# Reordering the norms of a ten-stage network kernel: high halves first, squares after them, the sum on VectorE

## The chip, the cores and the metric

The kernel runs on one core of one Trainium2 chip. The metric is the device time of one execution in microseconds (us). TensorE is called PE below, VectorE DVE, ScalarE ACT, GpSimd POOL and SyncE SP, as in the profile. A queue is the order in which one engine's instructions stand; every engine works its own queue in order and waits on semaphores for the others.

## The reference

A sequence of 512 tokens with 1024 features goes through a first block of two layers (each a feed-forward, a mixer, a feed-forward) and a second block (three branches and a feed-forward). Every part starts with an RMS norm:

```python
def rms_norm(x, w):
    xf = x.astype(jnp.float32)
    y = xf * lax.rsqrt(jnp.mean(xf * xf, axis=-1, keepdims=True) + NORM_EPS)
    return (y * w.astype(jnp.float32)).astype(x.dtype)

def swiglu_ffn(x, w_gate, w_up, w_down):
    return (jax.nn.silu(x @ w_gate) * (x @ w_up)) @ w_down
...
    for l in range(DEPTH):
        x = x + 0.5 * swiglu_ffn(rms_norm(x, ffn1_norm_w[l]), ffn1_w_gate[l], ffn1_w_up[l], ffn1_w_down[l])
        x = x + hybrid_mixer(rms_norm(x, mix_norm_w[l]), l, w_in[l], w_out[l], ...)
        x = x + 0.5 * swiglu_ffn(rms_norm(x, ffn2_norm_w[l]), ffn2_w_gate[l], ffn2_w_up[l], ffn2_w_down[l])
```

## The kernel before

**Layout.** The stream x is kept transposed in `x_T`, in 8 chunks of 128 features (partitions) by 512 tokens. Every fp32 product is made of three passes: operands are split into a high half (fp32r) and the rest, and PE multiplies high by high, low by high and high by low. `h_hi` is the high half of x times the norm's gain, made by ACT; `h_lo` is the rest, made by DVE in `h_rest`. A weight tile is 1024 x 128 numbers. SP loads it (`w_raw`), ACT makes `w_hi` (line 171), POOL makes `w_lo` (line 179). There are 4 slots for tiles; a slot's high half can be overwritten when PE has used the tile before it. The product of one tile with all of x is 24 matmuls (8 chunks, 3 passes, `column_product`, line 541; line 1295 in the mixer).

**The norm is split.** The factor rstd, one number for each token, is not applied to x. PE multiplies the weights by the unscaled h, and DVE multiplies by rstd when it takes a product out of PSUM. So PE can start on a part's first tile as soon as `h_hi` and `h_lo` of the chunks are there, and rstd is due only at the first eviction. To get rstd, ACT squares the 8 chunks (line 372), POOL adds them up (`sum_squares`, line 383, 7 adds into `acc`), PE sums over partitions with a matmul by ones (`sum_on`, line 407), ACT takes the root (`root_on`, line 417) and DVE the reciprocal (`invert_on`, line 426). The mixer and the first branch of the second block (called the LRU branch) also turn rstd into columns on PE (`turn_on`, line 412).

**Where PE meets the sum.** `sum_on` stands in PE's queue behind the part's first tile, and what follows in that queue waits with it. Only two feed-forwards have it behind two tiles (`late_sum`): the very first and the last.

**The end of a part.** The last product of a part (`rows_product`) finishes its 8 banks of PSUM one after another, 6 matmuls each (line 567 in a feed-forward, line 1510 in the mixer). DVE adds each bank to `x_T` (lines 605, 1990) and makes the low half of the chunk before it. Six norms are made at such an end: layer by layer feed-forward to mixer, mixer to feed-forward, feed-forward to the next part. I number them N1 to N6: N1 and N4 lead into the two mixers, N2, N3 and N5 into feed-forwards, N6 into the LRU branch. Two more norms, at the very start (`load_x`) and after the second block's branches (`post_norm`), already have all highs first, squares after, and the adds on DVE; the change doesn't touch them.

Of the kernel before, what the change touches and what calls it, by code (L numbers as in the profile page):

```python
# [8 lines left out]
ACT = mybir.ActivationFunctionType  # L9
ALU = mybir.AluOpType  # L10
# [6 lines left out]
KD = D // P  # L17
# [190 lines left out]
N_TILES = len(TILES)  # L208
# [152 lines left out]
    return a.sb("sq", [P, 2, SEQ]), a.sb("acc", [P, SEQ])  # L361


def squares_and_highs(c, act, g, scratch, summed_by_pe=False):

    sq, acc = scratch
    xb, ab = c.x_done.n, c.added.n
    for m in range(KD):
        act.wait_ge(c.x_done.sem, xb + m + 1)
        if m >= 3:  # L370
            act.wait_ge(c.added.sem, ab + m - 2 + summed_by_pe)
        act.activation(acc[:, :] if m == 0 else sq[:, m % 2, :], c.x_T[:, m, :], ACT.Square).then_inc(c.squared.sem, 1)
        act.activation(c.h_hi[:, m, :], c.x_T[:, m, :], ACT.Copy, scale=c.gains[:, g, m:m + 1]).then_inc(c.h_high.sem, 1)


def sum_squares(c, pool, scratch):
    sq, acc = scratch
    qb = c.squared.n
    for m in range(1, KD):
        pool.wait_ge(c.squared.sem, qb + m + 1)  # L380
        if m > 1:
            pool.drain()
        pool.tensor_tensor(acc[:, :], acc[:, :], sq[:, m % 2, :], ALU.add).then_inc(c.added.sem, 1)


def h_rest(c, dve, g, m):
    dve.wait_ge(c.h_high.sem, c.h_high.n + m + 1)
    dve.scalar_tensor_tensor(out=c.h_lo[:, m, :], in0=c.x_T[:, m, :], scalar=c.gains[:, g, m:m + 1],  # L388
                             in1=c.h_hi[:, m, :].bitcast(F32), op0=ALU.mult, op1=ALU.subtract).then_inc(c.h_low.sem, 1)
# [191 lines left out]
def rows_into_x(c, t0, n, hi, lo, ready, order, free, scale, g, scratch):  # L581

    w = c.w
    rows_product(c, t0, n, hi, lo, ready, order, free)

    @c.on.sync
    def _(sp):
        w.load_to(sp, t0 + n + SLOTS - 1)

    @c.on.scalar  # L590
    def _(act):
        for j in range(n - 1):
            w.high_to(act, t0 + j + 3)
        squares_and_highs(c, act, g, scratch)

    @c.on.gpsimd
    def _(pool):
        w.low_to(pool, t0 + n + 1)
        sum_squares(c, pool, scratch)

    @c.on.vector
    def _(dve):
        for m in range(KD):
            bank_closed(c, dve, t0 + n - 1, m)
            dve.scalar_tensor_tensor(out=c.x_T[:, m, :], in0=c.ps[:, m, :], scalar=scale, in1=c.x_T[:, m, :],  # L605
                                     op0=ALU.mult, op1=ALU.add).then_inc(c.x_done.sem, 1)
            if m:
                h_rest(c, dve, g, m - 1)
        h_rest(c, dve, g, KD - 1)

    c.closed.n += KD - 1
    normed(c)
# [14 lines left out]
        w.row(weight, k)  # L627


def ffn(nc, c, acc, scale, g, finish=None, turns=None, late_sum=False):  # L630

    w = c.w
    a = c.arena
    t0 = w.take(3 * KF)
    with a.scope():
        a_hi, a_lo = a.sb("a_hi", [P, KF, SEQ], F32R), a.sb("a_lo", [P, KF, SEQ], F32R)
        both = a.sb("both", [P, 4, SEQ])
        gt, up = both[:, 0:2, :], both[:, 2:4, :]  # L640
        sum_on, turn_on, root_on, columns_on, invert_on, done = finish_norm(c, acc, False)
        gb, ub, ob, pb, hb, lb = (x.n for x in (c.gate_out, c.up_out, c.opened, c.product, c.a_high, c.a_low))

        @c.on.sync
        def _(sp):
            w.load_to(sp, t0 + 2 * KF + SLOTS - 1)

        @c.on.gpsimd
        def _(pool):
            w.low_to(pool, t0 + 2 * KF + 2)  # L650

        @c.on.tensor
        def _(pe):
            for i in range(KF):
                p = i % 2
                if i >= 2:
                    pe.wait_ge(c.gate_out.sem, gb + i - 1)
                w.used_by(column_product(c, pe, t0 + 2 * i, c.ps[:, p, :], i == 0), t0 + 2 * i)
                if i == 0 and not late_sum:
                    sum_on(pe)  # L660
                if i >= 2:
                    pe.wait_ge(c.up_out.sem, ub + i - 1)
                w.used_by(column_product(c, pe, t0 + 2 * i + 1, c.ps[:, 2 + p, :]), t0 + 2 * i + 1)
                if i == 0 and late_sum:
                    sum_on(pe)
                if turns is not None and 1 <= i <= KD:
                    turns[0](pe, i - 1)

        @c.on.scalar
        def _(act):  # L670
            def high(i):
                act.wait_ge(c.product.sem, pb + i + 1)
                act.activation(a_hi[:, i, :], up[:, i % 2, :], ACT.Copy).then_inc(c.a_high.sem, 1)  # L673

            for i in range(KF):
                w.high_to(act, t0 + 2 * i + 3)
                if i == 0:
                    root_on(act)
                if i >= 1:
                    high(i - 1)  # L680
                act.wait_ge(c.gate_out.sem, gb + i + 1)
                act.activation(gt[:, i % 2, :], gt[:, i % 2, :], ACT.Silu).then_inc(c.opened.sem, 1)  # L682
                w.high_to(act, t0 + 2 * i + 4)
                if turns is not None and 2 <= i <= KD + 1:
                    turns[1](act, i - 2)
            high(KF - 1)

        @c.on.vector
        def _(dve):
            def multiply(i):  # L690
                dve.wait_ge(c.opened.sem, ob + i + 1)
                dve.drain()
                dve.tensor_tensor(up[:, i % 2, :], up[:, i % 2, :], gt[:, i % 2, :], ALU.mult).then_inc(c.product.sem, 1)  # L693

            def low(i):
                dve.wait_ge(c.a_high.sem, hb + i + 1)
                if i == KF - 2:
                    dve.wait_ge(c.rows_written.sem, c.rows_written.n)
                dve.tensor_tensor(a_lo[:, i, :], up[:, i % 2, :], a_hi[:, i, :].bitcast(F32), ALU.subtract)\
                    .then_inc(c.a_low.sem, 1)  # L700

            for i in range(KF):
                p = i % 2
                if i == 0:
                    invert_on(dve)
                if i >= 1:
                    multiply(i - 1)
                w.wait_used(dve, t0 + 2 * i)
                dve.tensor_tensor(gt[:, p, :], c.ps[:, p, :], c.rstd[:, :], ALU.mult).then_inc(c.gate_out.sem, 1)  # L709
                if i >= 1:  # L710
                    low(i - 1)
                w.wait_used(dve, t0 + 2 * i + 1)
                dve.tensor_tensor(up[:, p, :], c.ps[:, 2 + p, :], c.rstd[:, :], ALU.mult).then_inc(c.up_out.sem, 1)  # L713
            multiply(KF - 1)
            low(KF - 1)

        done()
        for x in (c.gate_out, c.up_out, c.opened, c.product, c.a_high, c.a_low):
            x.n += KF

        def ready(pe, j):
            pe.wait_ge(c.a_low.sem, lb + j + 1)

        def free(pe, m):
            if m in (0, 1):
                pe.wait_ge(c.gate_out.sem, gb + KF - 1 + m)
            elif m in (2, 3):
                pe.wait_ge(c.up_out.sem, ub + KF - 3 + m)

        args = (t0 + 2 * KF, KF, a_hi, a_lo, ready, (4, 5, 6, 7, 0, 2, 1, 3), free)  # L730
        scratch = both[:, 0:2, :], both[:, 2, :]
        if finish is None:
            rows_into_x(c, *args, scale, g, scratch)
        else:
            finish(args, scratch)
    return scratch[1]
# [460 lines left out]
def first_mixer(nc, c, p, acc, layer, scratch):  # L1197


    w = c.w  # L1200
    m = FirstMixer(nc, c.work, c.end)
# [61 lines left out]
    def _(pool):  # L1263
# [5 lines left out]
        for i, (r, n) in enumerate(((64, 8), (0, 4))):  # L1269
# [4 lines left out]
            pool.tensor_tensor(m.halves[r + 32:r + 32 + n, :], m.x72[r:r + n, :], m.halves[r:r + n, :].bitcast(F32), ALU.subtract)\  # L1274
                .then_inc(c.s_low.sem, 1)
            pool.drain()
        w.low_to(pool, t0 + N_TILES + KD + 1)
        sum_squares(c, pool, (m.scratch[0], m.scratch[1]))

    @c.on.tensor  # L1280
    def _(pe):
# [273 lines left out]
    def _(act):  # L1555
# [88 lines left out]
        for d in range(N_TILES + 1):  # L1644
# [35 lines left out]
            if d in (12, 13):  # L1680
                i = d - 12
# [46 lines left out]
        for j in range(1, KD):  # L1728
            w.high_to(act, t0 + N_TILES + j + 2)
        w.high_to(act, t0 + N_TILES + KD + 1)  # L1730
        squares_and_highs(c, act, 3 * layer + 2, m.scratch)

    @c.on.vector
    def _(dve):
# [253 lines left out]
        for b in range(KD):  # L1988
            bank_closed(c, dve, t0 + N_TILES + KD - 1, b)
            dve.tensor_tensor(c.x_T[:, b, :], c.x_T[:, b, :], ps[:, b, :], ALU.add).then_inc(c.x_done.sem, 1)  # L1990
            if b:
                h_rest(c, dve, 3 * layer + 2, b - 1)
        h_rest(c, dve, 3 * layer + 2, KD - 1)

    done()
    c.chunk_out.n += len(features)
# [1480 lines left out]
def second_block(nc, c, W, acc, scratch, scratch_win, gates, out):  # L3477
# [26 lines left out]
            post_norm(nc, c, (t0, KD, c.h_hi, c.h_lo, ready, (2, 3, 4, 5, 6, 7, 0, 1), free), scratch_n, mixed, W["norm_g"][1], g0 + 2)  # L3504
            acc = scratch_n[1]
    turns = turn_x(c)
    ffn(nc, c, acc, 1.0, None, lambda args, scratch_n: last_product(nc, c, args, scratch_n, W["norm_g"][3], out), turns, True)


FIRST = ["ffn1_norm_w", "ffn1_w_gate", "ffn1_w_up", "ffn1_w_down", "mix_norm_w", "w_in", "mlstm_gate_bias",  # L3510
# [22 lines left out]
def program(nc, A, out):  # L3533
# [3 lines left out]
    with ExitStack() as ctx:  # L3537
# [14 lines left out]
        c.on.vector(rows.lay_to)  # L3552
        c.on.sync(rows.write_to)
        for l, L in enumerate(layers):
            acc = ffn(nc, c, acc, 0.5, 3 * l + 1, late_sum=l == 0)
            acc = first_mixer(nc, c, c.params[l], acc, l, scratch[0:DF_HEADS])
            acc = ffn(nc, c, acc, 0.5, 3 * l + 3)
        second_block(nc, c, W, acc, scratch[DF_HEADS:], scratch_win, gates, out)
# [33 lines left out]
```

## Time and profile before

| what | value |
|---|---|
| median of 3 runs | 3328.47 us (3325.84 to 3329.88) |
| the profiled execution, its own time | 3328.33 us |
| its span, first to last instruction | 3326.6 us |
| PE busy | 3273.4 us, 98% of the span |
| DVE, ACT, POOL busy | 1199.0, 1232.4, 1382.4 us (36%, 37%, 42%) |
| mean granted TensorE clock | 0.994 of full speed |

The profile is of one execution. "Busy" of PE includes the filling of its pipeline, so 98% is not 98% of its peak. The granted clock is the share of full speed that PE was given: 1.00 is 2.4 GHz, 0.50 is 1.2 GHz. In a timeline row, the brackets say how long the engine had been idle before it and who ended that.

### The profile page before, as it was taken

The page shows a single profiled execution, that of the slowest core. Times are in us where ns is not written, and L with a number is a line of the kernel's source. Part 1 is how long each engine was busy: PE and PEld are TensorE (multiplying, and loading weights), DVE is VectorE, ACT ScalarE, POOL GpSimd, SP SyncE. Part 2 cuts the span into 40 slices and gives each one's busy share as a digit, 9 for nine tenths or more (in the row PEclk, how much of TensorE's full clock was granted, in tenths as well). Part 3 has the DMA queues.
Part 4 walks back from the last instruction along what each step waited for, and adds up shares of the span by engine and source line. Part 5 has one row for each costly group of instructions (what it writes and reads, how often), then busy time and mean ns, then how long its engine had stood idle before and what let it go on. Part 6 is the DMA issues. An engine that isn't in the chain of part 4 may idle for free.

```text
span 3326.6 us, 41202 instructions
## 1 busy us (share of the span) xinstructions
PE 3273.4 (98%) x16817; PEld 2685.7 (81%) x16817; DVE 1199.0 (36%) x2080; ACT 1232.4 (37%) x1870; POOL 1382.4 (42%) x614
## 2 busy tenths in 40 slices
PE   8999999999999999999999999999999999999998
PEld 6888888888888888888888887778866797878887
DVE  4220476332203220376332205743455333542211
ACT  4322445432314322435543223521365442343322
POOL 5444532454445444532354445563211242434442
PEclk9999999999999999999999999999999999999999
DMA  5333321233333333321233333238333431333332
GB/s 141 98 95 99 86 70 52 77 95 95 95 102 95 95 95 101 85 75 52 70 92 98 96 101 101 73 84 184 84 86 87 131 89 53 94 89 89 100 103 70
DMA packets 465577, 306.04 MB, mean 92 GB/s; under 512 B 68041, under 2 KB 437049, under 8 KB 465389
## 3 DMA queue, kind: packets, MB, share of 16 engines
q1 hardware_dynamic: 464568, 303.36, 32.3%
q8 instruction: 134, 2.20, 0.3%
q14 instruction: 55, 0.44, 0.0%
q10 hardware_dynamic: 820, 0.04, 0.0%
HBM read 296.72 MB, written 6.64 MB: 91 GB/s over the span
## 4 chain that ended last, share of the span: by engine, by line
PE 88%; DVE 7%; ACT 1%; DVEq 1%; issue 1%; DMA 0%; SPq 0%; ACTq 0%; POOL 0%
PE ps L541 36%; PE ps L559 13%; PE ps L3138 5%; PE ps L1303 4%; PE ps L955 3%; PE ps L2815 3%; PE ps L2460 3%; PE ps L1295 2%; PE ps L1510 2%; PE ps L1391 2%; DVE h_lo L388 1%; PE ps L3116 1%; PE ps L794 1%; PE ps L2139 1%; PE ps L2827 1%; PE ps L2859 1%
## 5 line engine op out<-in xcount | busy, mean ns | idle before, releaser
L179 POOL TENSOR_TENSOR w_lo<-w_raw,w_hi 128x1024 fp32r<-128x1024 f32 x518 | 1279.5, 2473 | 1899.6 <-ACT w_hi L171 1898.7
L171 ACT ACTIVATE w_hi<-w_raw 128x1024 fp32r<-128x1024 f32 x518 | 544.1, 1054 | 1007.7 <-PE ps L541 354.5
L541 PE MATMUL ps<-h_hi,w_hi 128*128 128x512 f32 x1952 | 768.1, 393 | 6.9 <-DVE h_lo L388 4.3
L541 PE MATMUL ps<-h_hi,w_lo 128*128 128x512 f32 x1952 | 760.3, 390 | 0.0
L541 PE MATMUL ps<-h_lo,w_hi 128*128 128x512 f32 x1952 | 760.1, 389 | 0.0
L541 PEld LDWEIGHTS ps<-h_hi,w_hi 128*128 128x128 f32 x1952 | 366.8, 188 | 89.3 <-issue 7.1
L541 PEld LDWEIGHTS ps<-h_lo,w_hi 128*128 128x128 f32 x1952 | 366.9, 188 | 78.5 <-issue 3.4
L541 PEld LDWEIGHTS ps<-h_hi,w_lo 128*128 128x128 f32 x1952 | 366.7, 188 | 77.1
L559 PE MATMUL ps<-a_hi,w_hi 128*128 128x512 f32 x640 | 249.0, 389 | 0.0
L559 PE MATMUL ps<-a_lo,w_hi 128*128 128x512 f32 x640 | 249.0, 389 | 0.0
L559 PE MATMUL ps<-a_hi,w_lo 128*128 128x512 f32 x640 | 249.0, 389 | 0.0
L713 DVE TENSOR_TENSOR both<-ps,rstd 128x512 f32<-128x512 f32 x110 | 76.1, 691 | 429.3 <-PE ps L541 429.3
L682 ACT ACTIVATE both<-both 128x512 f32<-128x512 f32 x110 | 69.5, 632 | 431.8 <-DVE both L709 431.8
L709 DVE TENSOR_TENSOR both<-ps,rstd 128x512 f32<-128x512 f32 x110 | 76.1, 692 | 410.5 <-PE ps L541 410.0
L605 DVE SCALAR_TENSOR_TENSOR x_T<-ps,x_T 128x512 f32<-128x512 f32 x32 | 21.8, 683 | 431.8 <-PE ps L567 431.8
L559 PEld LDWEIGHTS ps<-a_lo,w_hi 128*128 128x128 f32 x640 | 120.1, 188 | 25.1
L559 PEld LDWEIGHTS ps<-a_hi,w_lo 128*128 128x128 f32 x640 | 120.1, 188 | 25.0
L559 PEld LDWEIGHTS ps<-a_hi,w_hi 128*128 128x128 f32 x640 | 120.1, 188 | 24.8
L1303 PE MATMUL ps<-w_hi,h_hi 128*128 128x256 f32 x448 | 133.1, 297 | 0.5 <-ACT dqk L1577 0.5
L1303 PE MATMUL ps<-w_hi,h_lo 128*128 128x256 f32 x448 | 127.2, 284 | 0.0
L1303 PE MATMUL ps<-w_lo,h_hi 128*128 128x256 f32 x448 | 127.1, 284 | 0.0
L673 ACT ACTIVATE a_hi<-both 128x512 fp32r<-128x512 f32 x110 | 69.6, 633 | 64.4 <-DVE both L693 64.4
(495 smaller groups left out, 5294.1 us busy)
## 6 DMA issues: line engine op xcount, KB each, us to landing
w_raw<-in_w_in_dram SPq DMA_DIRECT2D x128, 512.0 KB, 3.9
w_raw<-in_ffn_w_gate_dram SPq DMA_DIRECT2D x88, 512.0 KB, 3.9
w_raw<-in_ffn_w_up_dram SPq DMA_DIRECT2D x88, 512.0 KB, 3.8
w_raw<-in_ffn_w_down_dram SPq DMA_DIRECT2D x88, 512.0 KB, 3.4
w_raw<-in_w_ffn_in_dram SPq DMA_DIRECT2D x44, 512.0 KB, 3.8
w_raw<-in_w_out_dram SPq DMA_DIRECT2D x24, 512.0 KB, 3.5
w_raw<-in_w_ffn_out_dram SPq DMA_DIRECT2D x22, 512.0 KB, 3.6
w_raw<-in_w_branch_dram SPq DMA_DIRECT2D x16, 512.0 KB, 4.1
```

The lines of the kernel that those rows point to most:

```text
L171: act.activation(self.hi[:, s, :, :], self.raw[:, s, :, :], ACT.Copy).then_inc(self.halved[s], 1)
L179: pool.tensor_tensor(self.lo[:, s, :, :], self.raw[:, s, :, :], self.hi[:, s, :, :].bitcast(F32), ALU.subtract)\
L541: mm = pe.matmul(out, w, (c.h_hi, c.h_lo)[low][:, k, :], start=(k == 0 and i == 0), stop=(k == KD - 1 and i == 2))
L559: mm = pe.matmul(c.ps[:, m, :], wt, (hi, lo)[low][:, j, :], start=(j == 0 and i == 0), stop=False)
L673: act.activation(a_hi[:, i, :], up[:, i % 2, :], ACT.Copy).then_inc(c.a_high.sem, 1)
L709: dve.tensor_tensor(gt[:, p, :], c.ps[:, p, :], c.rstd[:, :], ALU.mult).then_inc(c.gate_out.sem, 1)
L713: dve.tensor_tensor(up[:, p, :], c.ps[:, 2 + p, :], c.rstd[:, :], ALU.mult).then_inc(c.up_out.sem, 1)
L955: mm = pe.matmul(c.ps[:, b, :], a[:, j, t * P:(t + 1) * P], weight[:, s, 4 * half:4 * half + 4, :].rearrange("p k f -> p (k f)"), start=fi ...
L1303: mm = pe.matmul(ps[:, bank_of(d, q), (q % 2) * 2 * P:(q % 2 + 1) * 2 * P], (c.h_hi, c.h_lo)[low][:, 4 * half + k, q * P:(q + 1) * P], wt[ ...
L2460: mm = pe.matmul(ps[:, d % 2, :], wt, (c.h_hi, c.h_lo)[low][:, k, :], start=(k == 0 and x == 0), stop=(k == KD - 1 and x == 2))
L2815: mm = pe.matmul(ps[:, d % 2, :], wt, (c.h_hi, c.h_lo)[low][:, k, :], start=(k == 0 and i == 0), stop=(k == KD - 1 and i == 2))
L3138: mm = pe.matmul(ps[:, d % 2, :], wt, src[low], start=(k == 0 and n == 0), stop=(k == KD - 1 and n == 2))
```

## The change

At N1 to N6 ACT makes all eight high halves first (each as its chunk of x is ready), then the high half of the next part's third weight tile, then the eight squares. The seven adds move from POOL's queue to DVE's, behind the last low half. In the feed-forwards `sum_on` now always stands behind two tiles. In the mixer and in the LRU branch it stays behind one.

```diff
-def squares_and_highs(c, act, g, scratch, summed_by_pe=False):
+def highs_and_squares(c, act, g, scratch, t):
...
     for m in range(KD):
         act.wait_ge(c.x_done.sem, xb + m + 1)
+        act.activation(c.h_hi[:, m, :], c.x_T[:, m, :], ACT.Copy, scale=c.gains[:, g, m:m + 1]).then_inc(c.h_high.sem, 1)
+    c.w.high_to(act, t)
+    for m in range(KD):
         if m >= 3:
-            act.wait_ge(c.added.sem, ab + m - 2 + summed_by_pe)
+            act.wait_ge(c.added.sem, ab + m - 2)
         act.activation(acc[:, :] if m == 0 else sq[:, m % 2, :], c.x_T[:, m, :], ACT.Square).then_inc(c.squared.sem, 1)
-        act.activation(c.h_hi[:, m, :], c.x_T[:, m, :], ACT.Copy, scale=c.gains[:, g, m:m + 1]).then_inc(c.h_high.sem, 1)
...
-def sum_squares(c, pool, scratch):
+def sum_squares(c, dve, scratch):
...
     for m in range(1, KD):
-        pool.wait_ge(c.squared.sem, qb + m + 1)
-        if m > 1:
-            pool.drain()
-        pool.tensor_tensor(acc[:, :], acc[:, :], sq[:, m % 2, :], ALU.add).then_inc(c.added.sem, 1)
+        dve.wait_ge(c.squared.sem, qb + m + 1)
+        dve.drain()
+        dve.tensor_tensor(acc[:, :], acc[:, :], sq[:, m % 2, :], ALU.add).then_inc(c.added.sem, 1)
...
@@ -591,12 +594,11 @@
-        squares_and_highs(c, act, g, scratch)
+        highs_and_squares(c, act, g, scratch, t0 + n + 2)
...
-        w.low_to(pool, t0 + n + 1)
-        sum_squares(c, pool, scratch)
+        w.low_to(pool, t0 + n + 2)
...
         h_rest(c, dve, g, KD - 1)
+        sum_squares(c, dve, scratch)
...
@@ -656,12 +659,10 @@
-                if i == 0 and not late_sum:
-                    sum_on(pe)
...
-                if i == 0 and late_sum:
+                if i == 0:
                     sum_on(pe)
```

The same three edits are made by hand at the end of the mixer (lines 1277, 1731 and 1993 of before).

ACT's queue at N1 in the kernel before: the end of the alternation of squares (written to `both`) and highs, and what follows it.

```order
L372 ACTIVATE both_491<-x_T_50 128x512
L373 ACTIVATE h_hi_144<-x_T_50,gains_56 128x512
L372 ACTIVATE both_491<-x_T_50 128x512
L373 ACTIVATE h_hi_144<-x_T_50,gains_56 128x512
L171 ACTIVATE w_hi_150<-w_raw_148 128x1024 x2
L417 ACT_TABLE_LOAD
L417 ACTIVATE rstd_52<-ps,eps_72 128x512
```

The same place in the changed kernel. The highs are one run of 8, one `w_hi` stands ahead of the squares and one behind them.

```order
L171 ACTIVATE w_hi_150<-w_raw_148 128x1024 x21
L371 ACTIVATE h_hi_144<-x_T_50,gains_56 128x512 x8
L171 ACTIVATE w_hi_150<-w_raw_148 128x1024
L376 ACTIVATE both_491<-x_T_50 128x512 x8
L171 ACTIVATE w_hi_150<-w_raw_148 128x1024
L420 ACT_TABLE_LOAD
L420 ACTIVATE rstd_52<-ps,eps_72 128x512
```

DVE's queue at N1 in the changed kernel. In the kernel before, the row of `both` x7 isn't there and all others are (with line numbers 605, 388, 426); it stood on POOL.

```order
L391 SCALAR_TENSOR_TENSOR h_lo_146<-x_T_50,gains_56,h_hi_144 128x512
L607 SCALAR_TENSOR_TENSOR x_T_50<-ps,x_T_50 128x512
L391 SCALAR_TENSOR_TENSOR h_lo_146<-x_T_50,gains_56,h_hi_144 128x512 x2
L386 TENSOR_TENSOR both_491<-both_491 128x512 x7
L1889 TENSOR_SCALAR nbias_3044<-g_bias_78 72x1
L429 RECIPROCAL rstd_52<-rstd_52 128x512
L1750 TENSOR_TENSOR x_3027_3028<-ps,rstd_52 72x512
```

It moved in between the last low half and the reciprocal, and nothing else on DVE did.

## Rows read from the trace of the kernel before

**Rows 1.** The page's first part: busy us, share of the span, instructions.

```profile
PE 3273.4 (98%) x16817; PEld 2685.7 (81%) x16817; DVE 1199.0 (36%) x2080; ACT 1232.4 (37%) x1870; POOL 1382.4 (42%) x614
```

**Rows 2.** Chain that ended last, at N1: start us, us, what.

```profile
384.99 1.51 DVE h_lo L388
...
388.36 10.93 PE ps L1295 x48
```

**Rows 3.** Timeline of DVE at N1: start us, us, what, idle before.

```profile
371.60 0.69 DVE L605 SCALAR_TENSOR_TENSOR x_T<-ps,x_T 128x512 f32<-128x512 f32 x1 [107.30 <-PE ps L567]
...
372.96 0.69 DVE L605 SCALAR_TENSOR_TENSOR x_T<-ps,x_T 128x512 f32<-128x512 f32 x1 [0.67 <-PE ps L567]
...
373.61 0.79 DVE L388 SCALAR_TENSOR_TENSOR h_lo<-x_T,gains,h_hi 128x512 fp32r<-128x512 f32 x1
...
380.18 1.19 DVE L388 SCALAR_TENSOR_TENSOR h_lo<-x_T,gains,h_hi 128x512 fp32r<-128x512 f32 x1
...
389.12 3.35 DVE L426 RECIPROCAL rstd<-rstd 128x512 f32<-128x512 f32 x1 [2.57 <-ACT rstd L417]
```

**Rows 4.** Timeline of ACT at N1.

```profile
372.33 0.63 ACT L372 ACTIVATE both<-x_T 128x512 f32<-128x512 f32 x1 [0.97 <-DVE x_T L605]
...
384.25 0.71 ACT L373 ACTIVATE h_hi<-x_T,gains 128x512 fp32r<-128x512 f32 x1
...
384.87 1.99 ACT L171 ACTIVATE w_hi<-w_raw 128x1024 fp32r<-128x1024 f32 x2
```

**Rows 5.** Timeline of PE: first tile and sum at N1, at N3; turning at N6.

```profile
380.92 0.39 PE L1295 MATMUL ps<-h_hi,w_hi 128*128 128x512 f32 x1
...
387.34 1.02 PE L407 MATMUL ps<-both,ones 128*128 128x512 f32 x2
...
1028.17 0.39 PE L541 MATMUL ps<-h_hi,w_hi 128*128 128x512 f32 x1
...
1034.60 1.02 PE L407 MATMUL ps<-both,ones 128*128 128x512 f32 x2
...
2051.30 1.05 PE L412 MATMUL ps<-ident,rstd 128*128 128x1 f32 x8 [0.18 <-DVE rstd L426]
```

**Rows 6.** Timeline of ACT and DVE at the norm after `post_norm`.

```profile
2954.54 1.04 ACT L171 ACTIVATE w_hi<-w_raw 128x1024 fp32r<-128x1024 f32 x1
...
2956.72 6.60 DVE L883 TENSOR_TENSOR acc<-acc,sq 128x512 f32<-128x512 f32 x7 [0.96 <-ACT sq L852]
...
2961.78 0.63 ACT L852 ACTIVATE sq<-x_T 128x512 f32<-128x512 f32 x1
```

**Rows 7.** Chain that ended last, PE behind the same norm.

```profile
2951.27 12.64 PE ps L541 x48
...
2964.77 10.91 PE ps L541 x48
```

**Rows 8.** Timeline of ACT at the first norm.

```profile
30.87 1.28 ACT L417 ACT_TABLE_LOAD   x1
...
32.16 0.69 ACT L417 ACTIVATE rstd<-ps,eps 128x512 f32<-128x512 f32 x1
```

**Rows 9.** Timeline of PE: two pauses in the mixers.

```profile
421.54 1.78 PE L1337 MATMUL ps<-ident,xs 128*128 128x128 f32 x8 [2.58 <-ACT xs L1596]
...
1429.72 1.10 PE L1337 MATMUL ps<-ident,xs 128*128 128x128 f32 x8 [2.57 <-ACT xs L1596]
```

**Rows 10.** Stretches behind them: us, five engines' busy us (instructions), PEclk, DMA, GB/s.

```profile
421.80:425.30 3.50, 3.50 (x14) 3.03 (x13) 3.35 (x3) 0.64 (x1) 2.45 (x1) 0.52 0.18 62
...
1429.00:1433.00 4.00, 3.28 (x19) 2.86 (x20) 3.75 (x4) 1.61 (x2) 2.31 (x1) 1.00 0.40 125
```

**Rows 11.** Timeline of ACT and DVE at N6.

```profile
2042.14 0.19 ACT L2152 ACTIVATE lru_z<-lru_lam 128x8 f32<-128x8 f32 x1
...
2028.88 0.69 DVE L605 SCALAR_TENSOR_TENSOR x_T<-ps,x_T 128x512 f32<-128x512 f32 x1 [107.29 <-PE ps L567]
...
2047.88 3.36 DVE L426 RECIPROCAL rstd<-rstd 128x512 f32<-128x512 f32 x1 [4.13 <-ACT rstd L417]
```

More of the change, by code:

```diff
@@ L627, in plan_rows, with ffn @@
         w.row(weight, k)
-def ffn(nc, c, acc, scale, g, finish=None, turns=None, late_sum=False):
+def ffn(nc, c, acc, scale, g, finish=None, turns=None):
     w = c.w
@@ L1276, in _ @@
             pool.drain()
-        w.low_to(pool, t0 + N_TILES + KD + 1)
-        sum_squares(c, pool, (m.scratch[0], m.scratch[1]))
+        w.low_to(pool, t0 + N_TILES + KD + 2)
     @c.on.tensor
@@ L1730, in _ @@
         w.high_to(act, t0 + N_TILES + KD + 1)
-        squares_and_highs(c, act, 3 * layer + 2, m.scratch)
+        highs_and_squares(c, act, 3 * layer + 2, m.scratch, t0 + N_TILES + KD + 2)
     @c.on.vector
@@ L1993, in _ @@
         h_rest(c, dve, 3 * layer + 2, KD - 1)
+        sum_squares(c, dve, m.scratch)
     done()
@@ L3506, in second_block @@
     turns = turn_x(c)
-    ffn(nc, c, acc, 1.0, None, lambda args, scratch_n: last_product(nc, c, args, scratch_n, W["norm_g"][3], out), turns, True)
+    ffn(nc, c, acc, 1.0, None, lambda args, scratch_n: last_product(nc, c, args, scratch_n, W["norm_g"][3], out), turns)
 FIRST = ["ffn1_norm_w", "ffn1_w_gate", "ffn1_w_up", "ffn1_w_down", "mix_norm_w", "w_in", "mlstm_gate_bias",
@@ L3554, in program @@
         for l, L in enumerate(layers):
-            acc = ffn(nc, c, acc, 0.5, 3 * l + 1, late_sum=l == 0)
+            acc = ffn(nc, c, acc, 0.5, 3 * l + 1)
             acc = first_mixer(nc, c, c.params[l], acc, l, scratch[0:DF_HEADS])
```

## The prediction

> **What bounds the kernel now.** I read the page's busy times first: PE is busy for 98% of the span [rows 1], and the other engines for 36 to 42%. So the end moves only where PE's queue waits, and I went to the chain that ended last, to see where that is at the norms. At N1 it runs through the last low half, then through PE to the end of the third tile [rows 2]. N2 to N6 show the same picture. The timeline of DVE shows why the last low half is late. A bank of the last product closes every 1.36 us (x_T rows at 371.60 and 372.96), and the pair "add the bank, make the low half" takes as long when a low half takes 0.79 us. While POOL adds squares a low half takes 1.19 us, and the pair falls behind the banks [rows 3]. PE starts the mixer's first tile at 380.92 and reaches the sum at 387.34, 6.42 us later. At N3 it is 1028.17 to 1034.60, 6.43 us [rows 5]. Undisturbed, 48 matmuls take 10.91 us [rows 7], so a tile of 24 takes 5.45. Each norm thus costs PE about 0.95 us in waiting for a low half. That is all there is to win per norm: the sum itself is ready in time today.
>
> **What the change does to the low halves.** All three producers lose their obstacle: POOL no longer adds, and ACT no longer squares ahead of a high. DVE keeps up with the banks, so chunk 7 of x starts at 371.60 + 7 x 1.36 = 381.12 [rows 3]. ACT follows 0.73 us behind an x_T (371.60 to 372.33 [rows 3, 4]), so the last high runs from 381.85 to 382.56, and the last low half ends at 383.4. PE needs it at 380.92 + 21/24 x 5.45 = 385.7. The wait of 0.95 us is gone at all six norms.
>
> **What it does to the sum.** The squares now start after all highs and one `w_hi`, and the adds only after them. Steps, from the first x_T of the last product: 9.52 (seven banks) + 0.73 (to the last high) + 0.62 (high to `w_hi`, 384.25 to 384.87 [rows 4]) + 2.18 (`w_hi` to the first add, 2954.54 to 2956.72, at the norm after `post_norm`, which already has this order) + 6.60 (seven adds on DVE, one of them beside POOL's `w_lo`, as it will be here [rows 6]) = 19.65 us. The sum is ready at 371.60 + 19.65 = 391.25 at N1, which is 10.33 us after PE's start on the first tile. Seven adds on POOL ended in time for 387.34.
>
> **Feed-forwards (N2, N3, N5).** PE reaches the sum after two tiles, at 10.91 us, 0.57 us after it is ready. No wait. Gain: 3 x 0.95 = 2.9 us. Behind it everything is later by a tile: root, reciprocal, first eviction, and in ACT's queue behind that the fifth tile's `w_hi`. What covers this is two more tiles' work on PE (10.91 us), and the norm after `post_norm` shows it to be enough: behind its late sum PE ran the next 48 matmuls in 10.91 us without a gap [rows 7]. I cost it at nothing.
>
> **Mixers (N1, N4).** Here the sum stays behind one tile. PE gets there at 380.92 + 5.45 = 386.37 and waits until 391.30, 4.9 us. The sum's matmul starts 391.30 - 387.34 = 3.96 us later than now [rows 5]. Behind it in PE's queue stand all further tiles, so they shift by as much. Does the root come later still? Between square and root ACT has a `w_hi` and a table load. The last square starts 6.60 - (2961.78 - 2956.72) = 1.54 us before the adds end [rows 6], at 389.71; 0.63 for it, 1.04 for the `w_hi` and 1.28 for the table put the root at 392.66 [rows 6, 8]. With 0.69 for the root [rows 8], 3.35 for the reciprocal and 0.69 for an eviction as long as an x_T [rows 3], the bank for the third tile is free at 397.4, and PE, which starts the second tile at 391.30 + 1.02 (387.34 to 388.36 now [rows 2, 5]) and needs 5.45, comes at 397.8. So PE's shift is the one that counts, by 0.4 us. The Trainium skill (ScalarE: Activation LUTs, What ACT_TABLE_LOAD costs) gives a further 1.38 us for draining behind each switch of tables. By that the bank would be free 1.4 us later, each mixer would lose 1.0 us more, and the forecast below would be 3343.5. Here the load ends and the root starts without a gap, 30.87 + 1.28 to 32.16 [rows 8], so I go by the row.
>
> **LRU branch (N6).** Also behind one tile, and here the chain goes through the root: PE waits for the reciprocal to turn it, at 2051.30 [rows 5]. The adds end at 2028.88 + 19.65 = 2048.53 [rows 11], by the same steps. The last square runs from 2046.99 to 2047.62, and the branch's small activations follow it. Today it is 5.74 us from these to the reciprocal (2042.14 to 2047.88 [rows 11]) with two `w_hi` between; from now on there is one, 0.95 less (1.99 against 1.04 [rows 4, 6]). The reciprocal starts at 2052.4 and, with 3.36, ends at 2055.8. PE turns it then instead of at 2051.30: 4.5 us lost.
>
> **The clock.** Three pauses of 4.9 us are new. In this trace a pause of 2.58 us ahead of 421.54 [rows 9] was followed by 3.5 us at a granted clock of 0.52, that is 1.2 GHz, and one of 2.57 us ahead of 1429.72 was followed by 1.00, 2.4 GHz [rows 9, 10]. So even half as long a pause sometimes brings the clock down. The price is bounded by nothing from below and, from above, by the row where it happened in full at a first tile: 12.64 against 10.91 us, 1.73 [rows 7]. A longer pause can spend some of the slow stretch while PE stands still, so I take 1.5. In the LRU branch PE then ends its second tile at 2048.6 + 1.0 + 5.45 + 1.5 = 2056.5 (the 1.0 is the sum's own matmul), behind the reciprocal, and loses 5.2 instead of 4.5. The Trainium skill (TensorE: Matmul & The Clock Gate, HAM oscillation — how this bites in real kernels) says likewise that a matrix engine left idle drops to half its clock and has to earn the full one back.
>
> **Other queues.** POOL only loses work: its `w_lo` of the third tile comes some 2 us earlier, that of the fourth some 3 us later, well ahead of PE. SP's small loads in mixers and LRU branch wait for the last low half and go 3 us earlier. Nothing waits for either.
>
> **The sum.** -2.9 (three feed-forwards) + 2 x (3.96 + 1.5) = 10.9 + 5.2 = +13.2 us. The profiled execution took 3328.33 us, 0.14 below the median of 3328.47, so the forecast is **3341.5 us**. All that follows at a mixer's or the branch's start depends on PE's tiles or on rstd, so I see no slack further on that would take the shift back.
>
> **Rivals.**
> (1) The clock stays up in the three pauses, or falls in one at most. For it: the pause ahead of 1429.72. Against: these are twice as long. Then -2.9 + 7.9 + 4.5 = +9.5: 3337.8 us, with one fall 3339.
> (2) The sum is late in the feed-forwards too. Its margin there is 0.57 us; seven adds that each meet POOL's `w_lo` could take 0.4 us more apiece, as low halves do now (1.19 against 0.79 [rows 3]), 2.8 in all. PE would wait 2.2 us at three norms, and the other three sums would be as late: 3341.5 + 6 x 2.2, about 3355; with half of it 3346. Against: POOL has one `w_lo` to make in that time, and the 6.60 already holds it.
> (3) The other side: the lateness is hidden in the mixers and the branch, because their later work has pauses of its own (2.58 and 2.57 us [rows 9]), and what remains is the gain of the low halves: 6 x 0.95 = 5.7 us, 3322.6. That decides if tiles two and three aren't on the path. Against: the chain goes straight from the third tile's end to the mixer's convolutions on DVE [rows 2], and the pauses come after these.
> (4) The new order changes nothing that PE sees: if DVE paced the low halves without POOL too, the 0.95 us would stay, +2.9 on the sum: 3344.
>
> **Numbers.** Two or three falls of the clock 0.60, rival (1) 0.22, (2) 0.07, (3) 0.04, (4) 0.07. The range of 3335.5 to 3345 holds the forecast, (1), and (4). What a measurement of this kernel can tell from no change is about 0.2%, 6.7 us: slower begins at 3335.1. The forecast, (1), (2) and (4) lie beyond it. Slower 0.91, within 0.2% 0.06, faster 0.03.
>
> **What would show it.** Low halves of 0.8 us at the norms, and no wait of PE for them; at N1, N4 and N6 a wait of PE for DVE's `acc` of about 4.9 us ahead of the sum; none at N2, N3 and N5; a granted clock of 0.5 for some 3 us behind each of the three waits. I am wrong if the adds end sooner than 10 us after the first tile's start, if the mixer's third tile ends less than 3.5 us later than now, counted from the first tile's start, or if the clock stays at 1.00.

## The result, and the profile after

| | before | changed |
|---|---|---|
| median of 5 runs each | 3328.47 us (3325.84 to 3330.18) | 3344.35 us (3342.22 to 3349.18) |
| profiled execution | 3328.33 us (span 3326.6) | 3342.99 us (span 3341.2) |
| mean granted clock, profiled execution | 0.994 | 0.992 |

The changed kernel is slower: 1.0051 of before, interval 1.004 to 1.0061. On 3328.47 that is +17.0 us (+13.3 to +20.3). Forecast were +13.2 us, 3341.5, in a range up to 3345. The median of 3344.35 lies inside that range; the time that the ratio gives, 3328.47 + 17.0 = 3345.4, lies just above it. The profiled executions differ by 14.66 us.

The page's first part answers to [rows 1], and the group of PE's passes "high by high" in feed-forwards follows it (count, busy us, mean ns, idle us before it and who ended that):

```profile
PE 3277.4 (98%) x16817; PEld 2688.2 (80%) x16817; DVE 1218.5 (36%) x2122; ACT 1235.3 (37%) x1870; POOL 1322.8 (40%) x572
...
L544 PE MATMUL ps<-h_hi,w_hi 128*128 128x512 f32 x1952 | 768.2, 394 | 4.0 <-DVE h_lo L391 1.8
```

POOL has 42 instructions less, DVE 42 more. Busy shares tell nothing else here: 98% before and after. PE's waits do (total us, times, longest):

```profile
PE ps L410 <- DVE both L386: 14.4, 3, 4.8
...
PE ps L544 <- DVE h_lo L391: 1.8, 1, 1.8
```

The one wait for a low half of line 391 that is left (at 2964) is at the norm after `post_norm`, which the change doesn't touch. PE waits for the sum three times, 4.8 us each. The timeline of DVE at N1 (start, us, what, idle before) answers to [rows 3]:

```profile
371.58 0.69 DVE L607 SCALAR_TENSOR_TENSOR x_T<-ps,x_T 128x512 f32<-128x512 f32 x1 [107.29 <-PE ps L570]
...
376.27 0.74 DVE L391 SCALAR_TENSOR_TENSOR h_lo<-x_T,gains,h_hi 128x512 fp32r<-128x512 f32 x1
...
381.71 1.63 DVE L391 SCALAR_TENSOR_TENSOR h_lo<-x_T,gains,h_hi 128x512 fp32r<-128x512 f32 x2
384.65 6.59 DVE L386 TENSOR_TENSOR both<-both 128x512 f32<-128x512 f32 x7 [1.31 <-ACT both L376]
...
394.13 3.35 DVE L429 RECIPROCAL rstd<-rstd 128x512 f32<-128x512 f32 x1 [2.83 <-ACT rstd L420]
```

Low halves take 0.74 us instead of 1.19, and the last ends at 381.71 + 1.63 = 383.34, where 383.4 was expected. The adds end at 384.65 + 6.59 = 391.24 (expected 391.25). PE at the same place, for [rows 5]:

```profile
380.90 0.39 PE L1295 MATMUL ps<-h_hi,w_hi 128*128 128x512 f32 x1
...
386.12 0.39 PE L1295 MATMUL ps<-h_hi,w_lo 128*128 128x512 f32 x1
391.29 2.07 PE L410 MATMUL ps<-both,ones 128*128 128x512 f32 x2 [4.79 <-DVE both L386]
392.38 1.42 PE L1295 MATMUL ps<-h_hi,w_hi 128*128 128x512 f32 x1
393.59 0.63 PE L1295 MATMUL ps<-h_lo,w_hi 128*128 128x512 f32 x1
...
395.69 0.40 PE L1295 MATMUL ps<-h_hi,w_hi 128*128 128x512 f32 x1
```

The pause is 4.79 us (expected 4.9). What the reader is to see is the duration behind it. A matmul takes 0.63 us instead of 0.39, and the sum 2.07 instead of 1.02, up to 395.69. The stretches of the pause and behind it (us, busy us of the five engines, granted clock, DMA, GB/s):

```profile
386.40:391.00 4.60, 0.10 (x1) 0.00 (x0) 4.04 (x7) 3.82 (x6) 0.00 (x0) 0.76 1.08 305
391.00:395.00 4.00, 3.71 (x7) 2.29 (x8) 1.17 (x3) 2.25 (x3) 2.87 (x2) 0.50 0.26 66
395.00:399.00 4.00, 4.00 (x18) 3.29 (x17) 3.17 (x2) 0.65 (x2) 0.00 (x0) 0.92 0.43 126
```

The clock is at 1.2 GHz (0.50) from inside the pause until 4.3 us behind the sum's start, from 388.8 to 395.6:

```profile
388.80:395.60 6.80, 4.31 (x8) 2.79 (x9) 3.69 (x6) 4.18 (x5) 2.87 (x2) 0.50 0.61 166
```

The chain through N1, for [rows 2]:

```profile
391.25 0.04 issue
391.29 2.07 PE ps L410 x2
393.37 12.04 PE ps L1295 x48
405.41 0.02 issue
405.43 0.69 DVE xr L1753
```

It goes from the adds over the sum through PE's next two tiles to the mixer's eviction, at 405.43 instead of 399.3 (388.36 + 10.93 in [rows 2]).

**A ledger of the shift.** Every matmul of a run can be laid beside the same matmul of before. The difference of their start times, worked out so from the two traces, is the shift at that place (us; columns are the changed kernel and three of the kernels below):

| place (time in the kernel before) | changed | `again` | `fill` | `mix_only` |
|---|---|---|---|---|
| end of N1's first tile (386.6) | -0.88 | -0.94 | -0.88 | -0.93 |
| N1, two tiles on (400) | +6.12 | +5.62 | +4.13 | +5.61 |
| later in the mixer (560) | +7.77 | +7.30 | +4.39 | +5.88 |
| behind N2 (681) | +6.86 | +6.37 | +3.51 | +5.85 |
| behind N3 (1042) | +5.88 | +5.39 | +2.53 | +5.85 |
| behind N4 (1401) | +11.89 | +11.38 | +6.58 | +11.34 |
| later in the mixer (1540) | +10.14 | +9.66 | +4.80 | +9.68 |
| behind N5 (1692) | +9.25 | +9.39 | +3.96 | +10.08 |
| behind N6 (2060) | +14.49 | +14.40 | +8.40 | +16.07 |
| end | +14.65 | +14.38 | +7.46 | +17.02 |

In the changed kernel N1 costs 6.1, N4 6.0 and N6 5.2 us; N2, N3 and N5 give 0.91, 0.98 and 0.89. These six make 14.6, and the forecast had 13.2: the mixers were taken for 5.46 each. The two large steps between the norms are single falls of the clock that one execution has and the other hasn't: one at 467 in the changed kernel (+1.65), and one at 1470 that only the kernel before has (-1.75). Here they cancel. In `again` and `mix_only` the shift also drifts by 0.3 and 0.4 us between 1540 and N5. From 1660 on, N5 itself gives 0.54 in `again` and nothing in `mix_only`.

### The profile page after: what moved, and what is told of

It is laid out like the page before. It is cut to its first block, busy times and chain, and to the rows that moved or that the text cites. A ratio compares the mean times of both kernels' runs of the same rounds, so it can differ in the third digit from the quotient of the medians.

```text
span 3341.2 us, 41178 instructions
## 1 busy us (share of the span) xinstructions
PE 3277.4 (98%) x16817; PEld 2688.2 (80%) x16817; DVE 1218.5 (36%) x2122; ACT 1235.3 (37%) x1870; POOL 1322.8 (40%) x572
## 4 chain that ended last, share of the span: by engine, by line
PE 88%; DVE 7%; DVEq 1%; ACT 1%; issue 1%; DMA 0%; SPq 0%; POOL 0%; ACTq 0%
PE ps L544 37%; PE ps L562 13%; PE ps L3139 5%; PE ps L1303 4%; PE ps L956 3%; PE ps L2816 3%; PE ps L2461 3%; PE ps L1510 3%; PE ps L1295 2%; PE ps L1391 2%; PE ps L3117 1%; PE ps L795 1%; PE ps L2140 1%; PE ps L2828 1%; PE ps L2860 1%; PE ps L2838 1%
```

## The experiments

The theory of the prediction: low halves become faster, the sum comes late at N1, N4 and N6, and the pause brings the clock down on top. The rivals that were still open: the lateness alone is the loss, the clock being a by-product; the gain in the feed-forwards comes from the late sum and not from the faster low halves; the wait could be avoided by a later place for the sum.

**`fill`: the pause filled.** PE makes 20 throwaway matmuls (nothing reads their bank) ahead of the sum at N1, N4 and N6:

```diff
-    def sum_on(pe):
+    def sum_on(pe, fill=0):
+        for k in range(fill):
+            pe.matmul(c.ps[:, 7, :], c.h_hi[:, k % KD, 0:P], c.h_hi[:, k % KD, :], start=True, stop=True)
...
-                    sum_on(pe)
+                    sum_on(pe, 20)
```

> The changed kernel with 20 idle-time matmuls (into bank 7, overwritten by the sum) put in PE's queue ahead of the sum in both mixers and the LRU branch; 20 x 0.227 = 4.5 us, the length of the pause. Their results are thrown away. Theory A (each of the three pauses costs its 3.96 us of lateness, and the clock that falls in it about 2 us more): the granted clock stays at 1.00 there, the three shifts fall to 4.0, 4.0 and 4.5 us, time 3328.4 + 9.5 = 3338, and the runs spread as little as those of before (4 us). Theory B (the clock has no part, what exceeds the forecast is work of DVE, ACT and POOL that meets differently in the mixers): time stays at 3344 to 3345.

Measured: 3335.24 us (3333.17 to 3338.01), 1.0025 of before (1.0016 to 1.0034). Timeline of PE and the two stretches at N1:

```profile
386.34 4.70 PE L410 MATMUL ps<-h_hi 128*128 128x512 f32 x20
391.29 1.12 PE L412 MATMUL ps<-both,ones 128*128 128x512 f32 x2 [0.25 <-DVE both L386]
```

```profile
386.40:391.00 4.60, 4.60 (x21) 3.51 (x19) 4.04 (x7) 3.84 (x6) 0.00 (x0) 1.00 1.08 315
391.00:395.00 4.00, 3.75 (x15) 2.74 (x15) 1.98 (x3) 2.25 (x3) 2.91 (x2) 1.00 0.25 63
```

The sum starts at 391.29, exactly as in the changed kernel, and the clock stays at 1.00. So what PE does behind the pause differs here in the clock alone. Lateness costs 4.13 and 4.05 us in the mixers (forecast 3.96) and 4.44 in the branch (8.40 - 3.96; forecast 4.5). The clock costs 6.12 - 4.13 = 2.0 more at N1, 2.0 at N4 and 0.8 in the branch, 4.8 us in the profiled executions. The medians differ by 9.1 us (3344.35 - 3335.24). In the traces, 1.4 us more come from the fall at 467 and 1.1 from falls behind N6; the rest is in executions without a trace. A pause costs more than the wait that is seen.

The expected time of 3338 was missed by 2.8 us, though the three shifts came out as expected. They and the gain of the feed-forwards make 9.9 us, but this execution ended only 7.46 later than before: the fall at 1470 is missing in it (1.8), and those behind N6 leave it 0.9 better off (8.40 to 7.46). The other ten executions left no trace; why they are as short stays open.

**`fill10` and `again`: half the filling, and the changed kernel once more.** `fill10` has 10 for 20 in the same lines, `again` no edit.

> As the kernel fill, with 10 instead of 20 matmuls ahead of the sum at N1, N4 and N6, so that PE stands still for about 2.5 us instead of 4.8 and works for 2.3. Theory A1 (a pause of this length brings the clock down sometimes, as the pauses of 2.6 us in the mixers do): 3338 to 3341, between fill and the changed kernel, with a spread of its own. Theory A2 (2.5 us are enough each time): 3344. Theory A3 (they are not enough): 3335.

> The changed kernel unaltered, on one chip with the next kernel, for its spread and for where the clock falls in another execution. If the excess over the forecast comes from the clock at the three pauses and from falls elsewhere that come and go from run to run, the three shifts are again about 6.1, 6.1 and 5.2 us (the first tile's matmuls after each sum at 1.2 GHz), the falls in the rest of the mixers differ from those of the first profile, and the median lies at 3344 to 3346. If the first profile was a chance, one of the three shifts is near 4.

Measured: `fill10` 3339.55 us (3336.63 to 3343.9), 1.0034 (1.0021 to 1.0048); `again` 3342.72 us (3342.46 to 3346.7), 1.0046 (1.0033 to 1.0058). PE and stretches of `fill10` at N1:

```profile
386.28 2.43 PE L410 MATMUL ps<-h_hi 128*128 128x512 f32 x10
391.23 2.08 PE L412 MATMUL ps<-both,ones 128*128 128x512 f32 x2 [2.52 <-DVE both L386]
```

```profile
386.40:391.00 4.60, 2.31 (x11) 1.57 (x9) 4.04 (x7) 3.89 (x6) 0.00 (x0) 1.00 1.06 291
391.00:395.00 4.00, 3.77 (x8) 2.37 (x9) 1.18 (x3) 2.18 (x3) 2.87 (x2) 0.57 0.29 69
```

A pause of 2.52 us still brought the clock down at N1 and N4. One of 2.53 at N6 didn't (shift +4.44 there, as in `fill`). The time lies where the first theory had it (3338 to 3341). The same stretches of `again`, and under them the one in which the clock was low:

```profile
386.40:391.00 4.60, 0.04 (x1) 0.00 (x0) 4.04 (x7) 3.88 (x6) 0.00 (x0) 1.00 1.08 328
391.00:395.00 4.00, 3.77 (x8) 2.52 (x9) 1.63 (x3) 2.19 (x3) 2.88 (x2) 0.59 0.29 50
...
391.70:395.10 3.40, 3.40 (x8) 2.33 (x7) 1.49 (x1) 1.50 (x2) 2.47 (x2) 0.50 0.19 19
```

The same program pays differently. In the changed kernel's profile the clock was low at N1 from 388.8 to 395.6 us, 6.8 us, of which 4.3 lie behind the sum's start; in `again` from 391.7 to 395.1, 3.4 us, all behind it. The costs are 2.0 and 1.5 us (5.62 - 4.13). The mixers of these three traces fall into two kinds: low for 6.8 us at N4 of both, +6.0 each, against 4.05 with the clock up; low for 3.4 us at N1 and N4 of `mix_only`, +5.6 and +5.5. In the branch, where part is hidden, it is +5.2 and +5.0 with 3.4 us (the changed kernel and `again`) and +6.0 with 6.8 us (`mix_only`), against 4.44. `again` was expected at 3344 to 3346 with 6.1 us at N1 and came out lower in both.

**`split`: the new order only at N2, N3 and N5**, the old one (adds on POOL) at N1, N4 and N6.

```diff
-        highs_and_squares(c, act, g, scratch, t0 + n + 2)
+        if g == 3:
+            highs_and_squares(c, act, g, scratch, t0 + n + 2)
+        else:
+            squares_and_highs(c, act, g, scratch, False)
```

> The new order only at the three norms that lead into feed-forwards (N2, N3, N5); N1, N4 and N6 as before: squares alternate with highs, POOL adds. Theory A: three waits of PE for a low half go, 0.95 us each, nothing is added: 3328.4 - 2.9 = 3325.5, ratio 0.9991. Theory B (late sums in the feed-forwards cost something too, or the gain is taken back): 3328 or more.

**`mix_only`: the reverse.** New order at N1, N4 and N6, all else as before.

> The complement of split: the new order only at N1, N4 and N6, the feed-forwards' norms and sums as before. Theory A (effects add): the changed kernel without the gain of the feed-forwards, 3344.4 + 2.9 = 3347.3, ratio 1.0057. Theory B (part of the loss sits in the feed-forwards, at the sum behind two tiles): 3343 or less.

Measured: `split` 3326.18 us (3322.86 to 3326.99), 0.9992 of before (0.9983 to 1.0); `mix_only` 3345.35 us (3344.27 to 3345.79), 1.0054 (1.0041 to 1.0066). Expected were 3325.5 and 3347.3. Laid beside before, `split` shifts by -0.88, -0.98 and -0.9 at its three norms, and by nothing at N1, N4 and N6. `mix_only` stands still at N2 and N3 (table) and, counted from 1660 on, at N5. Gain and loss are apart, each at its places: 2.8 us against 17 in the profiled executions. By time alone `split` can't be told from before, since its interval reaches 1.0. The medians add up: -2.3 and +16.9 make 14.6, and the changed kernel has +15.9.

**`late_only`: before, with the sum behind two tiles in every feed-forward.** The rival said that the feed-forwards gain by this.

```diff
-            acc = ffn(nc, c, acc, 0.5, 3 * l + 1, late_sum=l == 0)
+            acc = ffn(nc, c, acc, 0.5, 3 * l + 1, late_sum=True)
...
-            acc = ffn(nc, c, acc, 0.5, 3 * l + 3)
+            acc = ffn(nc, c, acc, 0.5, 3 * l + 3, late_sum=True)
```

> The kernel before with one edit alone: in all feed-forwards PE takes the sum behind two tiles. Theory A: the wait for the last low half stays, the sum was in time already, rstd comes 5.5 us later and is covered by two tiles: no change, 3328.4 within 1 us. Theory B (a late rstd costs the feed-forwards something, the fifth weight tile comes late): slower, by up to 1.7 us at each of three places, 3333.

Measured: 3328.53 us (3326.56 to 3333.23), 1.0001 (0.9992 to 1.001). PE still stands 0.60 us for a low half at N2, and its sum needs no wait:

```profile
672.84 0.50 PE L541 MATMUL ps<-h_hi,w_hi 128*128 128x512 f32 x1 [0.60 <-DVE h_lo L388]
...
679.10 1.02 PE L407 MATMUL ps<-acc_norm,ones 128*128 128x512 f32 x2
```

That is the first theory (3328.4 within 1 us). The late sum by itself is worth nothing; it is what makes the new order affordable.

**`early_sum`: the changed kernel, with the feed-forwards' sum behind one tile again** (`late_sum=l == 0` restored).

> The changed kernel with the sum of the feed-forwards back behind one tile. Theory A: PE waits 4.9 us for the sum at N2, N3 and N5 too, and the clock falls there; each of the three turns from -0.95 to about +4.0 + 2.0: 3344.4 + 3 x 6.9 = 3365. Theory B (clock has no part): 3344.4 + 3 x 4.9 = 3359.

Measured, one run: 3366.82 us. PE and its clock at N2:

```profile
685.39 2.08 PE L410 MATMUL ps<-acc_norm,ones 128*128 128x512 f32 x2 [4.77 <-DVE acc_norm L386]
```

```profile
680.60:685.30 4.70, 0.02 (x1) 0.00 (x0) 4.15 (x7) 4.02 (x6) 0.00 (x0) 0.71 0.38 112
685.30:689.30 4.00, 3.91 (x7) 2.50 (x8) 1.11 (x2) 3.14 (x4) 2.35 (x1) 0.50 0.03 9
```

The same pause, the same half clock; the first theory had 3365. Laid beside before, the shift is +6.0 at N2, +6.8 at N3 and +6.3 at N5. The changed kernel has -0.9 to -1.0 there, so the late place saves 7.0, 7.8 and 7.2 us. Together that is 22.0, and the times differ by 22.5.

**`two_tiles`: the changed kernel with the sum behind two tiles in mixers and branch too.**

```diff
-                if d == 0 and q == 3:
+                if d == 1 and q == 3:
                     sum_on(pe)
```

> The changed kernel with the sum behind two tiles in the mixers and the LRU branch too. Theory A: PE no longer waits for the sum, but the third tile needs a bank that is only free after root, reciprocal and first eviction, 16.6 to 16.9 us after the first tile's start; PE gets there at 11.9 and waits as long as before, 4.9 us. Time as the changed kernel, 3344 within 2 us, with the wait now ahead of the third tile and the clock falling there. Theory B (the place of the sum is all that is wrong in the mixers): the three losses go, 3328.4 - 6 x 0.95 = 3322.7.

Measured: 3345.81 us (3340.18 to 3349.14), 1.0045 (1.0031 to 1.0058), as the first theory had it (3344 within 2 us). No gain on the changed kernel. PE at N1:

```profile
391.78 1.02 PE L410 MATMUL ps<-both,ones 128*128 128x512 f32 x2
397.84 0.77 PE L1295 MATMUL ps<-h_hi,w_hi 128*128 128x512 f32 x1 [5.04 <-DVE x L1750]
398.40 0.63 PE L1295 MATMUL ps<-h_lo,w_hi 128*128 128x512 f32 x1
```

The sum no longer waits, and PE stands as long one step later: the third tile needs the bank of the first, whose eviction (L1750) needs rstd. With the sum at 391.78, root, reciprocal and eviction follow to 397.7. The half clock comes too (0.63). In the feed-forwards the first four tiles have a bank each, so nothing stands there. In the branch `turn_on` stands right behind the sum now, and PE waits 5.6 us for the reciprocal; N6 costs 6.9 us instead of 5.2.

**`adds_pool`: ACT's new order, but POOL adds.**

```diff
         w.low_to(pool, t0 + n + 2)
+        sum_squares(c, pool, scratch)
...
-        sum_squares(c, dve, scratch)
```

> The changed kernel with the seven adds back on POOL, behind its weight low half, in the new order of ACT. An add takes 1.4 us there instead of 0.79 with its waits. Theory A: the sum is ready about 16 us after the first tile's start instead of 10.3; low halves stay at 0.75 us, since no add runs beside them; PE waits about 10 us at N1, N4 and N6 and 5 us with a fall of the clock at N2, N3 and N5: 3344.4 + 3 x 5.5 + 3 x 7 = 3382. Theory B (which engine adds matters little, the order of ACT sets the end of the sum): 3344 to 3350.

Measured, one run: 3377.96 us. POOL's rows and PE's at N1:

```profile
383.57 2.40 POOL L179 TENSOR_TENSOR w_lo<-w_raw,w_hi 128x1024 fp32r<-128x1024 f32 x1 [9.75 <-ACT w_hi L171]
386.13 1.27 POOL L386 TENSOR_TENSOR both<-both 128x512 f32<-128x512 f32 x1 [0.16 <-issue]
387.56 1.27 POOL L386 TENSOR_TENSOR both<-both 128x512 f32<-128x512 f32 x1 [0.16 <-issue]
```

```profile
395.99 2.08 PE L410 MATMUL ps<-both,ones 128*128 128x512 f32 x2 [9.49 <-POOL both L386]
```

An add comes every 1.43 us on POOL, every 0.78 on DVE (six in 6.59 - 1.89 us, behind a first one of 1.89), and the `w_lo` stands ahead of them all. ACT's order makes the sum late; DVE's adds soften it by 4.7 us. The first theory had 3382, and the second, that the adds' engine matters little, is out.

**`split_swap`: `split`, and at N1, N4 and N6 the high before the square of each chunk**, adds still on POOL.

```diff
     for m in range(KD):
         act.wait_ge(c.x_done.sem, xb + m + 1)
+        act.activation(c.h_hi[:, m, :], c.x_T[:, m, :], ACT.Copy, scale=c.gains[:, g, m:m + 1]).then_inc(c.h_high.sem, 1)
...
         act.activation(acc[:, :] if m == 0 else sq[:, m % 2, :], c.x_T[:, m, :], ACT.Square).then_inc(c.squared.sem, 1)
-        act.activation(c.h_hi[:, m, :], c.x_T[:, m, :], ACT.Copy, scale=c.gains[:, g, m:m + 1]).then_inc(c.h_high.sem, 1)
```

> As the kernel split, and at N1, N4 and N6 ACT makes the high half of a chunk ahead of its square instead of behind it; POOL still adds there. The last high should end 0.55 us earlier and the last low half with it, the sum 0.7 us later, at about 0.1 us ahead of PE. Theory A: 3325.5 - 3 x 0.55 = 3323.9, ratio 0.9986. Theory B (POOL's adds then end behind PE's arrival, or low halves are held by POOL's adds and not by ACT): no better than split, 3325.5.

Measured: 3323.7 us (3320.12 to 3326.66), 0.9988 of before (0.9979 to 0.9997). PE at N1:

```profile
387.06 1.12 PE L435 MATMUL ps<-both,ones 128*128 128x512 f32 x2 [0.17 <-POOL both L411]
```

The sum starts at 387.06 instead of 387.34: PE meets its low half half a microsecond sooner and then waits for POOL's last add, which sits right behind. Laid beside `split`, only some 0.1 us of it is left at N1 and 0.2 at N4; N6 keeps 0.5. So of the expected 3 x 0.55 the places show 0.8, and that the time met the expected 3323.9 is in part luck. It is the fastest kernel of this study, 4.8 us below before (2.5 below `split`, whose interval it overlaps), 0.14%, with an interval that just leaves out 1 and a size below the 0.2% that was taken for telling.

## Why the forecast came out 3 us low

**Low halves and feed-forwards: right.** 0.74 us each, no wait at any of the six norms, -0.9 us at N2, N3 and N5 (forecast -0.95). `split` shows the gain alone, `late_only` that it doesn't come from the late sum.

**The time of the sum: right.** The adds ended at 391.24, forecast 391.25. At N2 PE came 0.60 us behind them (685.39 and 685.99; forecast 0.57) and didn't wait, so rival (2) fell. PE's pause was 4.79 us, forecast 4.9, and the root came at 393.41 instead of 392.66: it waited 0.83 us for the sum's own matmul, slow at half clock. That stayed off PE's path, since its third tile began at 399.8 and its bank was free from 397.57 + 0.69 = 398.3.

**The shift by lateness: right.** 4.13 and 4.05 us with the clock up (`fill`), forecast 3.96; 4.44 in the branch, forecast 4.5. It was never taken back later, so rival (3) fell; nor did rival (4) hold.

**The clock fell: right, and its price is the step that failed.** Rival (1) is refuted by rows at 0.50 behind all three pauses and by `fill`. The mis-sized term of the sum is the 1.5 in 2 x (3.96 + 1.5). The prediction bounded the price "from above, by the row where it happened in full at a first tile", 1.73 us, then reasoned "A longer pause can spend some of the slow stretch while PE stands still, so I take 1.5". The runs showed that the slow stretch itself can be longer behind such a pause: low for 6.8 us at both mixers of the profiled execution. PE stood still for part of it, as the prediction reasoned, but 4.3 us at N1 were left behind the pause, and they cost 2.0 us. Where the clock was low for 3.4 us, all of it behind the pause, it cost 1.5. With 2.0 in the profiled execution the mixers took 12.1 us instead of 10.9, and the branch 5.2 as forecast (another execution of the same place, in `mix_only`, took 6.0). The bound of 1.73 was no bound, because in its row the clock was low for 3.4 us only, all of it from the tile's start on:

```profile
2951.10:2954.50 3.40, 3.23 (x8) 2.58 (x9) 3.40 (x7) 3.40 (x6) 0.00 (x0) 0.50 0.00 0
```

By the Trainium skill (TensorE: Matmul & The Clock Gate, HAM oscillation — how this bites in real kernels) idle gaps make the engine pay at half clock until the full one is earned back. The traces agree in kind: the clock was at 0.50 behind all three pauses. Why the same program once has 6.8 us of it and once 3.4 stays open.

**What the sum left out.** Of the 2.85 us by which the median lies above the forecast, 1.2 are this price in the mixers and 0.3 small remainders. The other 1.4 are the distance from the profiled execution (3342.99) to the median of its five, and no trace tells of them. In the same way 14.65 us explain the profiled execution, while the medians differ by 15.9 and the ratio gives 17.0; `again` gave 3342.72 us and a ratio of 1.0046, 15.3 us. The runs of one kernel spread over 1.5 to 9 us, and single falls of the clock at places that the change doesn't touch can move an execution by 1.4 to 1.8 us each: at 467 in the changed kernel and in `again` but not in `fill`, at 1470 in before but in none of the four. The range, which ended 3.5 us above the forecast, should have been wider upward for them. Whether the fall at 467 belongs to the shift that the pause causes or to chance was not settled. `two_tiles` and `early_sum` have it too, but `mix_only`, with the same +5.61 at 400 as `again` with +5.62, hasn't.

**The table load: right by the row.** In the changed kernel the root waited for PE's slow sum, so its place tells nothing. In `fill` it doesn't; timeline of ACT:

```profile
391.29 1.28 ACT L422 ACT_TABLE_LOAD   x1
392.59 0.69 ACT L422 ACTIVATE rstd<-ps,eps 128x512 f32<-128x512 f32 x1
```

The root follows 0.02 us behind the load. By the Trainium skill (ScalarE: Activation LUTs, What ACT_TABLE_LOAD costs) a switch of tables costs 1.38 us of draining besides the load. The trace doesn't agree: there is no such gap behind the load, and none ahead of it either, where the `w_hi` ends 0.02 us before it.

## What to carry to other kernels

Work that leaves the contended stretch is free only where its consumer comes later than its new ready time. Work out that time for every place where the pattern is repeated, and apply the change only there (`split`). If the wait can't be moved without meeting the next user of the same value (`two_tiles`), leave the old order. And price a pause of the matrix engine as the lateness plus the half-clock stretch behind it, here 4.1 + 1.5 to 2.0 us, and take the length of that stretch from a pause as long as the one expected.

## What was unexpected in the hardware

- The granted clock fell inside a pause of 4.8 us and stayed low for 6.8 us in all, or fell only as the pause ended and stayed low for 3.4; the same program showed both.
- Throwaway matmuls kept it at 1.00 through the whole pause and behind it. With half of them, a pause of 2.52 us was enough to lose it at two of three places.
- DVE's first add took 1.89 us in the chain beside POOL's `w_lo` of 2.4 us, the others 0.69. A low half took 1.19 us beside POOL's adds and 0.74 without; adding a bank to `x_T`, which reads PSUM and one tile of SBUF, took 0.68 and 0.69.
